# A two-layer encoder trunk on eight cores: order of ScalarE's work in the squared-ReLU MLP, place of a norm's spread, and two more landing places for weights

**Trace summary.** How to read it: one execution, slowest core, us unless ns; L and a number is a source line. 1 busy time by engine, 2 the same in 40 slices (tenths; PEclk the granted TensorE clock), 3 DMA queues, 4 the chain that set the end, 5 groups by cost and what they waited for, 6 DMA issues and landing times.

```text
span 986.7 us, 14897 instructions; the slowest of 8 cores (983.3 to 986.7 us)
## 1 busy us (share of the span) xinstructions
PE 968.8 (98%) x6086; PEld 914.4 (93%) x6086; DVE 625.5 (63%) x894; ACT 468.6 (47%) x760; POOL 15.8 (2%) x33
## 2 busy tenths in 40 slices
PE   8999999999999999999999999999999999999996
PEld 7899999999999999999999999999988899978884
DVE  5776677667885536763576456666543365679886
ACT  5612233335466412761267214753433454479875
POOL 0000000010000000000000000000000010000000
PEclk9999999999999999999999999999999999999999
DMA  8511111251122320332023211322253191288995
GB/s 251 175 65 43 64 44 65 65 170 65 44 64 86 107 86 23 92 123 86 22 85 116 100 44 65 103 90 86 67 176 122 52 303 57 69 287 259 336 322 171
DMA packets 32516, 114.74 MB, mean 116 GB/s; under 512 B 3920, under 2 KB 5072, under 8 KB 32320
## 3 DMA queue, kind: packets, MB, share of 16 engines
q1 hardware_dynamic: 29808, 103.30, 32.3%
q0 software_dynamic: 2496, 10.47, 3.6%
q10 hardware_dynamic: 144, 0.02, 0.0%
HBM read 113.25 MB, written 0.52 MB: 115 GB/s over the span
## 4 chain that ended last, share of the span: by engine, by line
PE 88%; DMA 5%; DVE 3%; ACT 2%; issue 1%; SPq 0%; ACTq 0%; DVEq 0%
PE PS L511 41%; PE PS L681 17%; PE PS L524 16%; PE PS L799 5%; DMA raw<-weights 3%; PE PS L871 2%; PE PS L516 2%; DMA X<-weights 1%; PE PS L861 1%; PE PS L848 1%; DVE A_lo L1647 1%; PE PS L846 1%; PE PS L566 1%; DVE W_lo L1340 1%; DVE more L1340 1%
## 5 line engine op out<-in xcount | busy, mean ns | idle before, releaser
L998 ACT CAST W_hi<-raw 128x1024 fp32r<-128x1024 f32 x92 | 96.0, 1048 | 159.6 <-PE PS L511 109.5
L511 PE MATMUL PS<-A_hi,W_hi 128*128 128x320 f32 x640 | 146.2, 310 | 2.8 <-DVE A_lo L1647 2.8
L511 PE MATMUL PS<-A_hi,W_lo 128*128 128x320 f32 x640 | 145.8, 309 | 0.0
L511 PE MATMUL PS<-A_lo,W_hi 128*128 128x320 f32 x640 | 145.8, 309 | 0.0
L1340 DVE TENSOR_TENSOR W_lo<-raw,W_hi 128x1024 fp32r<-128x1024 f32 x92 | 112.2, 1221 | 44.8 <-ACT W_hi L998 43.5
L511 PEld LDWEIGHTS PS<-A_hi,W_hi 128*128 128x128 f32 x640 | 106.8, 188 | 3.8 <-issue 3.8
L511 PEld LDWEIGHTS PS<-A_lo,W_hi 128*128 128x128 f32 x640 | 107.0, 188 | 0.0
L511 PEld LDWEIGHTS PS<-A_hi,W_lo 128*128 128x128 f32 x640 | 107.0, 188 | 0.0
L1689 DVE TENSOR_TENSOR M<-PS,R 128x640 f32<-128x640 f32 x32 | 26.4, 826 | 97.1 <-PE PS L511 97.1
L982 ACT ACTIVATE W_hi<-raw 128x512 fp32r<-128x512 f32 x96 | 58.7, 628 | 55.4 <-PE PS L511 29.9
L681 PE MATMUL PS<-G_hi,W_hi 128*128 128x320 f32 x256 | 79.7, 311 | 0.0
(11 more groups left out here) (284 smaller groups left out, 2010.3 us busy)
## 6 DMA issues: line engine op xcount, KB each, us to landing
raw<-weights SPq DMA_DIRECT2D x140, 512.0 KB, 3.7
X<-weights SPq DMA_DIRECT2D x29, 512.0 KB, 12.4
in_g<-weights SPq DMA_DIRECT2D x18, 512.0 KB, 11.1
M<-bias_in POOLq DMA_DIRECT2D x13, 320.0 KB, 4.8
X<-x_in SPq DMA_DIRECT2D x8, 320.0 KB, 9.5
X<-x_in POOLq DMA_DIRECT2D x8, 320.0 KB, 9.6
M<-x_in SPq DMA_DIRECT2D x8, 192.0 KB, 9.0
M<-rot POOLq DMA_DIRECT2D x1, 1024.0 KB, 8.0
```

What stands on the lines that cost most here:

```text
L511: last = pe.matmul(PS[:, pair_of(c) + half, 0:width], w[:, P * k:P * (k + 1)], x[:, k, first + width * half:first + width * (half + 1)], s ...
L998: act.copy(w_part(u, 0), landed_at(u)).then_inc(w_hi, 1)
```

**Old kernel.**

| what | measured |
|---|---|
| median of the timed runs | 987.96 us |
| the profiled execution: time, span of the slowest core (core 3) | 988.45 us, 986.7 us |
| spans of the eight cores | 983.3 to 986.7 us |
| TensorE busy | 968.8 us, 98% |
| VectorE busy | 625.5 us, 63% |
| ScalarE busy | 468.6 us, 47% |
| TensorE's share of the chain that ended last | 88% |
| TensorE in the up side of the block at 383.3 to 433.2 us | 49.25 of 49.90 us busy |
| ScalarE, VectorE there | 33.24, 35.34 us busy |
| mean DMA rate over the span; from 930 to 986.7 us | 115 GB/s; 258 GB/s |

**Task.**

```python
for layer in range(2):
    h = rms_norm(x, mix_norm[layer])
    if layer == 0:
        x = x + retention_pool_mixer(h, ...)      # retention, pooling, one projection back
    else:
        x = x + chunk_attention(h, ...)           # 16 heads, own chunk and 8 before it
    h = rms_norm(x, ffn_norm[layer])
    x = x + jnp.square(jax.nn.relu(h @ w_ffn_in[layer])) @ w_ffn_out[layer]   # 1024 -> 4096 -> 1024
return rms_norm(x, final_norm)
```

**Patch.** ScalarE now copies a product out of PSUM before it splits the weights five products on (it was the other way round). The norm's spread moves from behind product M7 of the second pair to behind M2 of the third, and its factor goes from M5 to M6 of the third pair. In a block's last pair, tile 5 is made at M2 and tile 6 at M3, ahead of the last product's copy, where both 6 and 7 were made after it. Layer 1 gets two more landing places from the fifth unit of its value and query weights on: one is the room of the pooling weights and a sum widened to 128x1024, the other lies at the end of M, which grows by 512 columns.

```diff
-RAW, IN_X, IN_G, ONCE = 4, 4, 2, 4
-U_IN_X, U_IN_G = U_K1B + 4, U_OUT1 + 6
+RAW, SPARE, IN_X, IN_G, ONCE = 4, 2, 4, 2, 4
+U_SPARE, U_IN_X, U_IN_G = U_VQ + 4, U_K1B + 4, U_OUT1 + 6
...
-LAND = places(RAW, {U_IN_X: IN_X * [N_UNITS], U_IN_G: IN_G * [N_UNITS] + ONCE * [1]})
+LAND = places(RAW, {U_SPARE: SPARE * [N_UNITS], U_IN_X: IN_X * [N_UNITS], U_IN_G: IN_G * [N_UNITS] + ONCE * [1]})
...
-        WP = sb("WP", [P, GROUPS * P])
+        spare = sb("spare", [P, D])
+        WP, sum5 = spare[:, 0:GROUPS * P], spare[:, D - BANK:D]
...
-        M = sb("M", [P, 13440])
+        M = sb("M", [P, 13952])
...
+            if n < SPARE:
+                return (spare[:, :], m(12928, D))[n]
+            n -= SPARE
...
+                elif u >= U_SPARE:
+                    sp.wait_ge(r_ready, 3)
                 sp.dma_start(landed_at(u), weights[u]).then_inc(raw_landed[place], 16)
...
-                    if fb == 0 and (j, name) == (1, "M7"):
+                    if fb == 0 and (j, name) == (2, "M2"):
                         norm_spread(1, WB, bank=0)
...
-                    if i and i + EARLY < PRODUCTS:
-                        split_product(PRODUCTS * fb + i + EARLY)
-                    elif i in (PRODUCTS - 4, PRODUCTS - 2):
-                        split(U_MLP0 + 2 * KT * fb + KT + (i == PRODUCTS - 2))
+                    last = j == PAIRS_FB - 1
                     if name not in ("M2", "M3", "M7"):
                         act.wait_ge(up_done, PRODUCTS * fb + i + 1)
                     if name == "M1":
                         if j >= 2:
                             act.wait_ge(a_ready, KT * fb + 2 * j - 3)
                         act.copy(c1[j % 2][:, 0:HW], up_ps(j, 0)).then_inc(q_kept, 1)
-                        if i == 0:
-                            split_product(PRODUCTS * fb + EARLY - 1)
-                            split_product(PRODUCTS * fb + EARLY)
-                        if j:
-                            tile_hi(fb, 2 * j - 2)
...
                     if name == "M6":
                         act.copy(c1[j % 2][:, HW:WIN], up_ps(j, 0)).then_inc(u_kept, 1)
-                    if name == "M3" and j:
+                    if i == 0:
+                        split_product(PRODUCTS * fb + EARLY - 1)
+                    if i + EARLY < PRODUCTS:
+                        split_product(PRODUCTS * fb + i + EARLY)
+                    elif i in (PRODUCTS - 4, PRODUCTS - 2):
+                        split(U_MLP0 + 2 * KT * fb + KT + (i == PRODUCTS - 2))
+                    if name == "M1" and j:
+                        tile_hi(fb, 2 * j - 2)
+                    if name == ("M2" if last else "M3") and j:
                         tile_hi(fb, 2 * j - 1)
+                    if name == "M3" and last:
+                        tile_hi(fb, KT - 2)
                     if fb == 0 and i == AT[1, "M3"]:
                         norm_root(1, WB)
-                    if fb == 0 and i == AT[2, "M5"]:
+                    if fb == 0 and i == AT[2, "M6"]:
                         norm_factor(1, WIN, bank=0, func=ACT.Square)
-                tile_hi(fb, KT - 2)
                 tile_hi(fb, KT - 1)
```

More of the change, by code:

```diff
@@ L229, in trunk @@
         fin = sb("fin", [P, 8])
-        sum5 = sb("sum5", [P, BANK])
         m_at = place()
-        M = sb("M", [P, 13440])
+        M = sb("M", [P, 13952])
         PS = ctx.enter_context(nc.psum_tensor("PS", [P, 8, BANK], F32))
@@ L357, in w_part @@
             return more[n - IN_G_SLOTS][lo][:, :]
-        raw_landed = [sem(f"raw_landed{i}") for i in range(RAW + IN_X + IN_G + ONCE)]
+        raw_landed = [sem(f"raw_landed{i}") for i in range(RAW + SPARE + IN_X + IN_G + ONCE)]
         w_hi, w_lo, unit_done, unit_read = sem("w_hi"), sem("w_lo"), sem("unit_done"), sem("unit_read")
@@ L474, in _ @@
             pool.dma_start(M[:, 0:2 * S], rot).then_inc(rot_landed, 16)
-            pool.dma_start(WP[:, :], w_pool).then_inc(wp_landed, 16)
+            pool.dma_start(WP, w_pool).then_inc(wp_landed, 16)
             pool.dma_start(dec, decay).then_inc(dec_landed, 16)
```

**Outcome.** The edit hardly moved the run time (-0.28%).

The changed kernel took 985.59 us against 988.39 us before (medians of 10 runs each), a ratio of 0.9972 with an interval of 0.9963 to 0.9982: 2.8 us faster, where 7.2 us were forecast.

What follows compares the result with a forecast made beforehand. TensorE, busy 98% of the span, was taken to bound the kernel, so only its idle times could be won: 2.4 + 2.8 + 1.4 + 0.6 = 7.2 us, from 988.0 to 980.8 us, range 978.8 to 983.6.

Steps and rivals of the forecast that it cites:

- TensorE waits for A_lo because tiles 6 and 7 come late, so 2.8 us go: End of each of four blocks: 0.7 to 0.8 us TensorE waits vanish with tile 6 made beside the last product; 2.8 us.
- The spread three products later takes the 2.4 us wait for R_tok away: First block of layer 0's MLP: the reciprocal is there three products later, about 5.3 us; 2.4 us gained.
- the dip: Granted clock at 0.71 and 0.72 for six microseconds after the R_tok wait: 1.7 us, a third counted, 0.6 us.
- 1.4 us of waits for weights, most of it goes: Last stage: two more landing places let the queue run two units ahead; most of 1.4 us goes, 1.4 us counted.
- Copies first, feared to delay the splits: Rival: 112 products each wait 0.1 us for their weight split, 11 us lost, about 992 us; slower given 0.03.

**Why the prediction was half right.**

The time fell as forecast, but by 2.8 us in place of 7.2 us. The main cause of the shortfall: moving tile 6 ahead put ScalarE's copy of a block's last product behind three passes of 0.7 us on that tile, and the program does not let TensorE start the down side before that copy. The idle time at the start of each of the four down sides grew from 0.7 to 1.67 us. With the wait for the copy moved behind the down side's first unit the changed kernel took 977.42 us in place of 985.59 us, and the idle times were gone.

- **"TensorE waits for A_lo because tiles 6 and 7 come late, so 2.8 us go": wrong, and the step that failed.** It took over the instruction that the view of waits names as the end of each wait. The timeline of before shows that ScalarE's copy ended at 433.03 us and TensorE started at 433.23, while A_lo of tile 6 began at 435.22, after the start. With the old order of tiles and only the wait for the copy moved, the kernel before took 984.66 us against 988.72 us and no wait for A_lo was left. The 2.8 us were the copy, and the change made them 6.8 us. With tile 6 alone put back behind the copy the changed kernel took 981.26 us, 4.3 us less. Term as forecast: 2.8 us gained; as measured: some 4 us lost.
- **The order of ScalarE's queue was the thing to follow.** In the changed kernel the copy started at 430.88 us, behind the third pass on tile 6, though its product had ended at 429.85. The Trainium skill, page "Perfetto Trace Analysis", section "Tensor Engine Instruction (MATMUL, LD_WEIGHTS)", says that ScalarE takes its instructions strictly in order; the trace agrees.
- **"The spread three products later takes the 2.4 us wait for R_tok away": right.** With the spread put back alone the kernel took 990.05 us, 4.5 us more, and the 2.4 us wait was there again. The rest is mostly the granted clock: it fell to 0.50 for 3 us behind that wait on core 1, about 1.7 us in all on that core. The forecast had counted 0.6 us of the dip; for the slowest core of before it was all of it.
- **"1.4 us of waits for weights, most of it goes": right in kind, too small.** Without the two landing places the kernel took 989.04 us, 3.5 us more. The forecast counted only the three waits that the view lists. On core 3, TensorE's chain from the block of 42 matmuls in the last stage to its last matmul went from 887.74 to 980.49 us before (92.75 us) and from 886.32 to 975.52 us after (89.20 us): 3.55 us, of which 1.4 us were listed. The rest lay in time shown as busy: there a matmul's record lasts 0.39 us while in a stream the next starts 0.23 us behind it, so up to 0.16 us of each delay does not show as idle. From 960 to 970 us TensorE was "100% busy" both times, but 39 matmuls start before and 43 once the weights came in time.
- **Copies first, feared to delay the splits: no cost seen, and little gain.** The products of a block run end to end, 336 matmuls in 49.23 us, 0.147 us each, as before. A 0.4 us wait for one copy, in the first block, went away. No run has this part of the change alone.
- **That the time fell at all was in part luck.** With the R_tok wait, the weights and the clock at their forecast sizes, 2.4 + 1.4 + 0.6 = 4.4 us, the 4.0 us lost to the late copy would have left 0.4 us; the weights and the clock were worth more than forecast.

Corrected for the slowest core of before: 2.4 (R_tok) + 0.4 (that copy) + 1.7 (clock) + 3.5 (weights) - 4.0 (the late copy) = 4.0 us. The spans of core 3 differ by 986.7 - 981.5 = 5.2 us, 0.7 us of it before the first norm. But the time is that of the slowest core: on cores without the clock dip the sum is 1.7 us less, 2.3 us, and the measured 2.8 us lies between. The account closes to about 1 us, no better: the runs that undid one part each give 4.5 + 3.5 - 4.3 = 3.7 us, and the spans of single cores fell by 1.2 to 5.2 us. What the rest is stays open.

**What to carry to other kernels.**

When a wait has several conditions, take each one the program states, ask whether the work behind it needs it so early, and look up when it was met; the one the view names may have ended a tenth of a microsecond sooner by chance. Before moving work forward on an engine that runs in order, list what then comes behind it and who waits for that: here a copy of 0.43 us that the program has TensorE wait for at once was put behind 2.2 us of work on a tile that it reads only some 5 us later. And where a stage is fed by transfers, count the instructions that start in a stretch, not busy time, to see what it loses.

**What the runs showed of the hardware.**

- The same 2.4 us of idle TensorE is followed by a fall of the granted clock on some cores and not on others of the same execution: on cores 1 to 4 in the profiled execution of before, on 0, 1, 3, 4 and 7 with the spread put back. The deepest stretch shows 0.50, that is the lower of the two levels (1.2 of 2.4 GHz), so one short wait costs 2.4 or 4.1 us by the core.
- Two matmuls of 128x320 take 0.53 us behind a gap and 0.45 us in a stream. With the four gaps gone each down side also got 0.23 us shorter (56.55 to 56.32 us), some 0.16 us of it the end of the matmul before the gap.
- In the last stage the transfers of one core ran at 318 to 340 GB/s with the 16 DMA engines all busy (955 to 970 us, before), with all eight cores loading. The Trainium skill, page "HBM Reference", section "Specifications (TRN2)", gives about 358 GB/s per core; these rows stay some 5 to 11% below it, while one row of the changed kernel (955 to 960 us) shows 360 GB/s.
